# A two-part network on one core: six modulation tiles move to the first router, the scan state is laid out by position and segment, scan tables are computed between the norm's tiles

## The edit

Six of the 22 modulation tiles of the scan block (those of the last layer's first norm and its gate) are multiplied in the first router instead, while VectorE does the top-k; GpSimd finishes them. The store of x that the router issued at its start is issued by tiles in the block before it. The tokens' chunks are numbered by position in the segment first and segment second, so that the scan's inner axis is contiguous; x is loaded in that order in 8 pieces for each pair of tiles, and the block behind the scan puts the order right in its copies. Real and imaginary part go through one VectorE instruction where that is possible. The scan's tables are computed after norm tiles 3 to 6 in the first block, and the first two weight tiles are issued ahead of the small loads.

```diff
-N_MOD1 = N_MOD - N_MOD0
+N_MOD1 = 16
+N_MOD2 = N_MOD - N_MOD0 - N_MOD1
...
 block_first:
-                sp.dma_start(xa[:, 2 * q:2 * q + 2], io["x"].rearrange("b (c t) d -> (b c) t d", t=T_CH)[:, 2 * q:2 * q + 2]).then_inc(x_in[q], 16)
+                for c in range(SEG_L):
+                    sp.dma_start(xa[N_SEG * c:N_SEG * (c + 1), 2 * q:2 * q + 2],
+                                 io["x"].rearrange("b (n c t) d -> c (b n) t d", t=T_CH, c=SEG_L)[c, :, 2 * q:2 * q + 2]).then_inc(x_in[q], 16)
...
             for i in range(NT):
                 if i + 2 < NT:
                     fol.dve_var(dve, i + 2)
                 fol.dve_tile(dve, i)
                 if i + 2 < NT:
                     fol.dve_rst(dve, i + 2)
+                if i == 3:
+                    coefficients()
+                if i == 4:
+                    inputs()
+                if i == 5:
+                    powers(2, 5)
+                if i == 6:
+                    powers(5, 9)
...
 block_ssm:
-    S = cr.at(A_SS, 2, NPAIR, SCOL)
+    S = cr.at(A_SS, 2, NPAIR, SEG_L + 1, N_SEG)
...
+            def add_times(dst, s_, a, t1, t2, joined=True):
+                if joined:
+                    tt(t1, s_, a[0], ALU.mult)
+                    ln(tt(t2, s_, a[1], ALU.mult))
+                else:
+                    for r in range(2):
+                        tt(t1[:, r], s_[r], a[0], ALU.mult)
+                        last = tt(t2[:, r], s_[r], a[1], ALU.mult)
+                    ln(last)
+                tt(t1[:, 0], t1[:, 0], t2[:, 1], ALU.subtract)
+                ln(tt(t1[:, 1], t1[:, 1], t2[:, 0], ALU.add))
+                if joined:
+                    return tt(dst, dst, t1, ALU.add)
+                tt(dst[:, 0], dst[:, 0], t1[:, 0], ALU.add)
+                return tt(dst[:, 1], dst[:, 1], t1[:, 1], ALU.add)
...
                 for q in range(1, SEG_L):
-                    ln(add_times([Sg[r][:, js, :, q] for r in range(2)], [Sg[r][:, js, :, q - 1] for r in range(2)], a, t1, t2))
+                    ln(add_times(S[:, :, js, q + 1], S[:, :, js, q], a, spare[:, :, js], t2h))
...
 block_a_out:
-                nc.vector.tensor_copy(yT[:, dch].rearrange("p (c t) -> p t c", t=T_CH)[:, 4 * h:4 * h + 4],
-                                      cr.bank[v % 2][:, :].rearrange("p (t c) -> p t c", t=4)).then_inc(t_empty, 1)
+                nc.vector.tensor_copy(yT[:, dch].rearrange("p (n q t) -> p t q n", t=T_CH, q=SEG_L)[:, 4 * h:4 * h + 4],
+                                      cr.bank[v % 2][:, :].rearrange("p (t q n) -> p t q n", t=4, q=SEG_L)).then_inc(t_empty, 1)
...
 block_out (the blocks ahead of both routers):
+            if router is not None:
+                for i in range(nt):
+                    sp.wait_ge(fol.fin, i + 1)
+                    sp.dma_start(x_d[i * P:(i + 1) * P, :], Xr[:, i]).then_inc(x_st, 16)
+                sp.wait_ge(x_st, 16 * nt)
...
 block_router:
-            sp.dma_start(x_d.rearrange("(i p) d -> p i d", p=P)[:, 0:nt], Xr[:, 0:nt]).then_inc(x_st, 16)
-            sp.wait_ge(x_st, 16)
+            if l == 0:
+                for n in range(N_MOD2):
+                    sp.wait_ge(v_used, n + 1)
+                    cr.load_w(sp, cr.next_tile(W_MOD2 + n))
...
+            if l == 0:
+                for n in range(N_MOD2):
+                    cr.wait_w(pe, W_MOD2 + n)
+                    mod_matvec(cr, cs, cr.w(W_MOD2 + n), cr.bank[7], n, n == N_MOD2 - 1).then_inc(v_used, 1)
+                pe.wait_ge(v_row, 1)
+                mod_columns(cr, sel, mrow, cr.bank[2][:, 0:12 * N_MOD2], N_MOD2).then_inc(v_tr, 1)
             pe.wait_ge(tk, 1)
```

More of the change, by code:

```diff
@@ L68 @@
 W_EOUT = W_EIN + 4
-W_MOE0 = W_EOUT + 2
+W_MOD2 = W_EOUT + 2
+W_MOE0 = W_MOD2 + N_MOD2
 W_OIN = W_MOE0 + 6 * NE
@@ L404, in block_first @@
                  both(lambda k, i: hT[:, k, i * P:(i + 1) * P], lambda i: cr.gain(GS_A), lambda i: cr.shift(MC_A, V_C)), [],
-                 cr.small[:, 300:332], lambda eng, i: eng.wait_ge(x_in[i // 2], 16), junk=cr.score_view(3, 2))
+                 cr.small[:, 300:332], lambda eng, i: eng.wait_ge(x_in[i // 2], 16 * SEG_L), junk=cr.score_view(3, 2))
     NU = 32
@@ L414, in _, with load_x @@
         def _(sp):
+            def load_x(q):
+                for c in range(SEG_L):
+                    sp.dma_start(xa[N_SEG * c:N_SEG * (c + 1), 2 * q:2 * q + 2],
+                                 io["x"].rearrange("b (n c t) d -> c (b n) t d", t=T_CH, c=SEG_L)[c, :, 2 * q:2 * q + 2]).then_inc(x_in[q], 16)
+            cr.load_w(sp, 0)
+            cr.load_w(sp, 1)
             for dst, src in ((are, "a_re"), (aim, "a_im"), (ldt, "a_ldt"), (c_r, "c_re"), (b_r, "b_re"), (b_i, "b_im")):
                 sp.dma_start(dst, io[src]).then_inc(s_in, 16)
-            def load_x(q):
-                sp.dma_start(xa[:, 2 * q:2 * q + 2], io["x"].rearrange("b (c t) d -> (b c) t d", t=T_CH)[:, 2 * q:2 * q + 2]).then_inc(x_in[q], 16)
-            cr.load_w(sp, 0)
-            cr.load_w(sp, 1)
             load_x(0)
@@ L620, in _, with coefficients, inputs, powers @@
             mod_finish(cr, ln, psM[0], modb[:, 0:16], 0, 16, ((GS_A, 0, MC_A + 8, V_C),))
+            ar, ai = pw[:, :, 1], pwi_[:, :, 1]
+            bc = lambda v: v.unsqueeze(2).broadcast_to([P, NPAIR, GRP])
+            t16 = tmp9[:, :, 0, :]
+            def coefficients():
+                dve.wait_ge(s_e, 5)
+                ln(nc.vector.memset(pw[:, :, 0], 1.0))
+                ln(nc.vector.memset(pwi_[:, :, 0], 0.0))
+                ln(tt(ar, mag, cn, ALU.mult))
+                ln(tt(ai, mag, sn, ALU.mult))
+                ln(ts(nr, ar, -1.0, None, ALU.add))
+                ln(tt(cfr, nr, are, ALU.mult))
+                ln(tt(q1, ai, aim, ALU.mult))
+                ln(tt(cfr, cfr, q1, ALU.add))
+                ln(tt(cfr, cfr, den, ALU.mult))
+                ln(tt(cfi, ai, are, ALU.mult))
+                ln(tt(q1, nr, aim, ALU.mult))
+                ln(tt(cfi, cfi, q1, ALU.subtract))
+                ln(tt(cfi, cfi, den, ALU.mult))
+            def inputs():
+                ln(tt(bb_r, b_r, bc(cfr), ALU.mult))
+                ln(tt(t16, b_i, bc(cfi), ALU.mult))
+                ln(tt(bb_r, bb_r, t16, ALU.subtract))
+                ln(tt(bb_i, b_i, bc(cfr), ALU.mult))
+                ln(tt(t16, b_r, bc(cfi), ALU.mult))
+                ln(tt(bb_i, bb_i, t16, ALU.add))
+            def powers(lo, hi):
+                for t in range(lo, hi):
+                    pr, pi_ = pw[:, :, t - 1], pwi_[:, :, t - 1]
+                    ln(tt(q1, pr, ar, ALU.mult))
+                    ln(tt(q2, pi_, ai, ALU.mult))
+                    ln(tt(pw[:, :, t], q1, q2, ALU.subtract))
+                    ln(tt(q1, pr, ai, ALU.mult))
+                    ln(tt(q2, pi_, ar, ALU.mult))
+                    ln(tt(pwi_[:, :, t], q1, q2, ALU.add))
             for i in range(NT):
@@ L738, in block_ssm @@
     pw = sm[:, 300:300 + 2 * NPAIR * SEG_L].rearrange("p (r j q) -> p r j q", r=2, q=SEG_L)
-    ta, tb = cr.at(A_SS + 2 * NPAIR * SCOL, 2, 480), cr.at(A_M + 2048, 2, 512)
-    Sg = [S[:, r, :, 1:SCOL].rearrange("p j (n q) -> p j n q", q=SEG_L) for r in range(2)]
+    spare, tb = cr.at(A_V, 2, NPAIR, 9, GRP)[:, :, :, 0], cr.at(A_M + 2048, 1024)
     modb, sel, cs = mod_parts(cr)
@@ L787, in _ @@
                     to_columns(n // 8 - 1)
-            to_columns(2)
+            to_columns(1)
             for b in range(8):
@@ L803, in _ @@
                             rows = slice(64 * h, 64 * h + 64)
-                            last = nc.tensor.matmul(banks[h][:, q * P:(q + 1) * P], S[rows, r, j, 0:NCH],
+                            last = nc.tensor.matmul(banks[h][:, q * P:(q + 1) * P], S[rows, r, j, 0:SEG_L].rearrange("p q n -> p (q n)"),
                                                     V[r][rows, j, 1:9, :].rearrange("p t c -> p (t c)"),
@@ L819, in _ @@
                 act.wait_ge(b_full, j + 1)
-                nc.scalar.activation(S[:, :, j, 1:SCOL], cr.bank[j % 4][:, 0:2 * P].rearrange("p (r n) -> p r n", r=2),
+                nc.scalar.activation(S[:, :, j, 1:SEG_L + 1].rearrange("p r q n -> p r (q n)"), cr.bank[j % 4][:, 0:2 * P].rearrange("p (r n) -> p r n", r=2),
                                      ACT.Copy).then_inc(b_empty, 1)
-            for b in range(3):
+            for b in range(2):
                 row(b)
@@ L834, in _ @@
             tt = nc.vector.tensor_tensor
[L835 to L852, removed]
+            nc.vector.memset(S[:, :, :, 0, 0:1], 0.0)
+            def add_times(dst, s_, a, t1, t2, joined=True):
[13 more added lines that the diff above has]
+                return tt(dst[:, 1], dst[:, 1], t1[:, 1], ALU.add)
             ln(nc.vector.memset(pw, 0.0))
@@ L857, in _ @@
             ln(tt(pw[:, 1, :, 0], pw[:, 1, :, 0], a8i, ALU.add))
+            t1, t2 = spare[:, :, :, 0], tb[:, 0:2 * NPAIR].rearrange("p (r j) -> p r j", r=2)
+            both_r = lambda v: v.unsqueeze(1).broadcast_to([P, 2, NPAIR])
```

(74 more changed lines are left out.)

## The computation

```python
def _modulation(c, w, b, n):
    m = jax.nn.silu(c) @ w + b
    return jnp.split(m[:, None, :], n, axis=-1)

def _s5_mixer(h, w_in, log_dt, A_re, A_im, B_re, B_im, C_re, C_im, D, w_glu, b_glu, w_out):
    u, z = jnp.split(h @ w_in, 2, axis=-1)
    mag = jnp.exp(ar * dt)
    abar_r, abar_i = mag * jnp.cos(ai * dt), mag * jnp.sin(ai * dt)
    ...
    _, _, s_r, s_i = lax.associative_scan(_cplx_combine, (a_r, a_i, bu_r, bu_i), axis=1)
    y = (jnp.einsum('blgp,gcp->blgc', s_r, C_re) - jnp.einsum('blgp,gcp->blgc', s_i, C_im))
    y = jax.nn.gelu(y.reshape(bsz, L, SSM_WIDTH) + D * u)
    y = y * jax.nn.sigmoid(y @ w_glu + b_glu) * jax.nn.silu(z)
    return y @ w_out
```

## Where the time went without the edit

| | us |
|---|---|
| time before, median of 3 | 4844.03 (4843.54 to 4848.12) |
| the profiled execution's own time | 4849.16 |
| its span | 4847.3 |
| PE busy | 4442.7 (92%) |
| DVE busy | 1506.1 (31%) |
| ACT busy | 976.2 (20%) |
| POOL busy | 267.4 (6%) |

### Its profile

How to read it: one execution, slowest core, us unless ns; L and a number is a source line. 1 busy time by engine, 2 the same in 40 slices (tenths; PEclk the granted TensorE clock), 3 DMA queues, 4 the chain that set the end, 5 groups by cost and what they waited for, 6 DMA issues and landing times. The chain is left out here.

```text
span 4847.3 us, 60086 instructions
## 1 busy us (share of the span) xinstructions
PE 4442.7 (92%) x24520; PEld 2853.2 (59%) x24520; DVE 1506.1 (31%) x4011; ACT 976.2 (20%) x2107; POOL 267.4 (6%) x344
## 2 busy tenths in 40 slices
PE   7996899999999999897799999979889995999996
PEld 3442544444565554553688888865456653888885
DVE  4509222211485323743311111121235534111111
ACT  2011122111465202642100000021025531000001
POOL 0000000000121000000000100000000000000000
PEclk9998999999999999998899999989999997999998
DMA  7569301122321112102477777751150002888887
GB/s 275 216 110 384 98 33 43 65 85 85 115 105 36 44 50 77 55 15 109 165 254 257 254 266 251 256 177 57 50 163 18 19 19 96 297 319 319 310 314 255
DMA packets 122936, 741.20 MB, mean 153 GB/s; under 512 B 13200, under 2 KB 47248, under 8 KB 87296
## 3 DMA queue, kind: packets, MB, share of 16 engines
q1 hardware_dynamic: 96000, 654.83, 37.2%
q0 software_dynamic: 25840, 83.12, 5.6%
q10 hardware_dynamic: 912, 0.76, 0.1%
HBM read 653.75 MB, written 85.43 MB: 152 GB/s over the span
## 5 line engine op out<-in xcount | busy, mean ns | idle before, releaser
L365 PE MATMUL psum<-w_ring,arena 128*128 128x512 f32 (+3 forms) x2760 | 1131.6, 570 | 25.0 <-PEq L160 19.0
L2202 PEld LDWEIGHTS psum<-arena,w_ring 128*128 128x128 f32 x8192 | 1021.3, 192 | 15.3 <-issue 15.3
L2202 PE MATMUL psum<-arena,w_ring 128*128 128x160 f32 (+1 forms) x8192 | 1025.7, 288 | 4.2 <-ACT arena L2284 2.7
L365 PEld LDWEIGHTS psum<-w_ring,arena 128*128 128x128 f32 x2760 | 529.5, 194 | 581.0 <-issue 533.7
L365 PE MATMUL psum<-arena,w_ring 128*128 128x512 f32 (+1 forms) x1648 | 705.8, 586 | 2.8 <-DVE arena L298 1.6
L365 PEld LDWEIGHTS psum<-arena,w_ring 128*128 128x128 f32 x1648 | 310.6, 192 | 363.3 <-issue 359.1
L2217 PE MATMUL psum<-w_ring,arena 128*128 128x512 f32 x1024 | 450.0, 593 | 0.0
L2343 DVE TENSOR_TENSOR arena<-arena,psum 128x320 f32<-128x320 f32 (+1 forms) x128 | 58.1, 454 | 964.6 <-PE psum L2202 964.6
L1363 PE MATMUL psum<-arena 64*128 64x256 f32 (+5 forms) x1056 | 320.2, 527 | 32.0 <-PEq L160 30.4
L2217 PEld LDWEIGHTS psum<-w_ring,arena 128*128 128x128 f32 x1024 | 190.2, 191 | 214.4 <-issue 214.4
L2268 ACT ACTIVATE arena<-psum 128x320 f32<-128x320 f32 (+1 forms) x128 | 52.5, 410 | 1309.9 <-PE psum L2202 1309.9
(11 more groups left out here) (349 smaller groups left out, 2976.5 us busy)
## 6 DMA issues: line engine op xcount, KB each, us to landing
w_ring<-in_wstream SPq DMA_DIRECT2D x264, 2048.0 KB, 7.8
xn_rows<-arena POOLq DMA_DIRECT2D x18, 512.0 KB, 2.9
arena<-x_rows SPq DMA_DIRECT2D x9, 1024.0 KB, 9.1
arena<-f_rows SPq DMA_DIRECT2D x8, 1024.0 KB, 7.7
x_rows<-arena SPq DMA_DIRECT2D x1, 5120.0 KB, 14.4
arena<-in_x SPq DMA_DIRECT2D x4, 1024.0 KB, 28.8
u_T<-arena POOLq DMA_DIRECT2D x16, 256.0 KB, 2.6
z_T<-arena POOLq DMA_DIRECT2D x16, 256.0 KB, 2.8
```

Of the source, the lines that this page charges most:

```text
L365: last = cr.nc.tensor.matmul(bank_ap, l, r, start=(k == 0), stop=(k == len(pairs) - 1))
L2202: last = nc.tensor.matmul(half(bank0 + v)[:, c], w[:, k, m * P:(m + 1) * P], xT[:, k, :], start=(k == 0), stop=(k == KT - 1))
```

## On the chip

New time over old: 0.9962, so close to no change.

| | before | after |
|---|---|---|
| median, 6 runs each | 4843.78 us | 4826.09 us |
| range | 4842.49 to 4850.04 | 4825.63 to 4830.41 |
| ratio, 95% interval | | 0.9962 (0.9949 to 0.9975) |
| profiled execution, own time / span | 4849.16 / 4847.3 | 4825.84 / 4824.1 |

The kernel became 17.7 us faster (12 to 25 by the interval). Forecast was 33 us, to 4811, and the time lies above the range's end of 4824. The profiled execution of before was 5.4 us above its median, so the spans differ by more (23.2 us) than the medians.

A forecast was written before the change was run, and what follows sets the result against it. The prediction took weight-tile DMA, full at 429 GB/s, to bound the scan stage. Six tiles fewer (29.3 us) plus the table wait (3.9) gave 33 us, 4844 to 4811 us, with 4801 to 4824 in 8 of 10 cases.

The forecast's parts named there:

- Six tiles less at 4.89 us each take 29.3 us off the scan block: Scan stage, bound by streamed weight tiles: six fewer 2,097 KB tiles at 4.89 us each save 29.3 us.
- The tiles fit in the first router beside the top-k: First router: TensorE idles 36.4 us with DMA at 0 GB/s, so six tiles' 29 us of DMA fit.
- The scan's new layout only keeps the tiles' gain whole: Scan stage: the old scan would cost 3 to 4 us; the shorter scan's gain is mostly hidden, keeping the 29 us whole.
- TensorE's wait of 3.9 us for the last scan table goes: Norm stage ahead of the scan: tables move into gaps between tiles, removing TensorE's wait of 3.9 us.
- The sum had no cost in it: Whole kernel: only gains were added, 29.3 + 3.9 = 33 us, 4844 to 4811.
- the unlikely way to a slower kernel: Start and router: x in 32 pieces costs some 14 us, tiles delay the chain 29 us, ending at 4854; slower 0.03.
- The store of x buys nothing: First router: the store, now issued by tiles earlier, was already beside the top-k chain, so moving it gains nothing.

## Looking back

### Why the prediction was wrong

The main cause of the outcome: moving the six tiles out of the scan block brings 28 to 34 us, and the rest of the change gives 11 to 17 us of it back, by how the sets of runs are compared. With the tiles alone moved, the kernel took 4812.7 us against 4846.9 of the kernel before; with everything but the tiles changed, 4857.3 us against 4846.6. The forecast of 4811 us missed because it put the costs of the rest at nothing: x loaded in 32 narrow pieces (7.6 us at the start) and the store of x ahead of the barriers (5.6 us at the two gaps).

- **Six tiles less at 4.89 us each take 29.3 us off the scan block: right.** It was the step that carried the sum. The block's part up to the output products shrank by 29.2 us in the two traces, by 30.0 with the tiles alone moved, and grew by 28.1 with only the tiles put back. The medians give up to 34 us; the few us beyond the block aren't explained.
- **The tiles fit in the first router beside the top-k: right.** From the router's first transposes to the top-k's result passed 42.5 us before as well as after, with the DMA engines at 357 to 423 GB/s where they had stood still, and TensorE's idle time fell from 36.4 to 7.6 us.
- **The scan's new layout only keeps the tiles' gain whole: right, and even that was little.** The old scan was expected to hold TensorE back by 3 to 4 us, and did so by 2.1 us. VectorE's scan as a whole shrank from 124.7 to 103.0 us (before 356.1 to 480.8, after 358.7 to 461.7), nearly all of it off the path.
- **TensorE's wait of 3.9 us for the last scan table goes: right in the trace, not seen in the time.** The way from the first product to the scan block took 300.1 us against 304.9, and 297.8 to 302.6 in all kernels with the tables moved. But with the two losses below undone, the kernel took 4812.9 us, with the tiles alone moved 4812.7.
- **The sum had no cost in it: here it failed.** The prediction named x in 32 pieces of 16 partitions only as the unlikely way to a slower kernel, with 14 us at the start, and gave it no weight in the likeliest case. It cost 7.6 us at the first product (58.6 against 51.1 us); with x in four transfers again, and nothing else, the first product was back at 51.1 and the time at 4813.8 us, 12.3 less. The mechanism is the rate: while only pieces were in flight, the DMA engines were busy at a share of 1.03 but moved 193 GB/s, against 435 in the same window of before. A pair of token tiles is 1.05 MB, so 5.4 us instead of 2.4, and the first product needs two pairs: by this estimate about 6 us of the 7.6; the rest is open. The pieces also held the queue (8.0 us for the first eight, and the third weight tile was issued at 13.2 us instead of 5.4), but that alone shows no cost: with x in four transfers one weight tile held it for 5.75 us, and the first product came at 51.1 us all the same. The Trainium skill's page "SBUF — State Buffer", section "Door 1: The DMA port swizzle", says that a transfer to partitions 0 to 15 reaches 4 of the 16 ports and gets at most about 109 GB/s, and its section "Can I just issue two DMAs to hit both halves?" that two transfers aren't fused and only one transfer over all 128 partitions hits all 16 ports. By that page the pieces would have been expected slow, and the trace agrees that they are, though with 193 GB/s for many pieces in flight it shows more than the 109 for one. No run separates the few partitions of a piece from its small size (128 KB), so which of the two makes it slow is not shown.
- **"The store of x buys nothing": wrong in sign.** Issued by tiles in the block ahead, its last part has to land before the sync queue goes on to the two next weight tiles. These went out at 2245.0 us, 2.3 instead of 6.5 us before the last store of normed rows, which then landed after 11.2 instead of 7.6 us, and TensorE's transposes started 1.9 us behind that landing, in both kernels. The gap of TensorE ahead of the routers' transposes grew from 4.0 to 7.6 us and from 3.5 to 5.5 us. With the store back in the routers the gaps were 4.2 and 3.0 us and the kernel took 4818.7 us, 7.4 less than the changed one. In all eight traces the first gap is 6.8 to 7.8 us with the store by tiles and 4.0 to 4.9 without. That the landing is slow because the weight tiles share the DMA engines with it is argued from these times and was not tried by itself.
- **The rest.** The two losses undone together gave 4812.9 us, 13.2 of the 15.1 us between forecast and result, and 33.8 us under the kernel before beside it, where the sum had said 33. The single gains (12.3 and 7.4) add up to more than the joint one; the traces put 7.5 us on the start and 5.6 on the gaps, 13.1 in all, and the excess is taken for scatter. The kernels with x in four transfers leave out the reordering of the tokens that the new scan layout needs, so the 7.5 us are what this load costs and not what a usable kernel with the new layout would win back; no run tried one. The order of the small loads and of the first weight tiles was tried too: 4815.0 against 4813.8 us, no effect.

### What to carry to other kernels

A reordering that is paid for with smaller transfers has its price where DMA is the limit: compare the GB/s at a full DMA share, not the share alone. Here the change was best made in its one large part: the tiles alone gave 4812.7 us and needed neither the new load nor the new store. Before spreading a store into an earlier block, ask what stands behind it on its queue, and what the barrier at the block's end waits for. And when a change has one large part that is read well, as the tiles here, look for the small parts' costs with the same care: they took back a third or more of the gain.

### What the runs showed of the hardware

- A DMA share of 1.0 does not mean full rate. Eight transfers of 128 KB to 16 partitions each, in place of one of 1 MB to 128, gave 193 GB/s at a share of 1.03; whole transfers gave 421 to 435. Whether the 16 partitions or the 128 KB make the difference is not shown.
- The issue of DMAs on the sync queue is quick at first, 0.4 to 0.6 us for one, and can then be held for several us: the eight pieces of the first pair took 8.0 us, the next 24 took 11.1, and with x in four transfers a single weight tile took 5.75. With the DMA engines full meanwhile, that cost the start nothing.
- VectorE pays for stride. A multiplication of 256 elements from data strided by eight took 0.62 us in the kernel before, 512 elements in contiguous runs of 16 took 0.69 us after the change (L839 of before and L855 of after, below). The Trainium skill's page "SBUF — State Buffer", section "Door 1: The DMA port swizzle", says that full rate needs several accesses in one 16-byte line and that each crossing to a new line pays; the trace agrees, with about 0.8 ns for each element as an estimate from a strided and a contiguous operation of 256 in the kernel before (0.62 and 0.42 us, L839 and L843).

```profile
L1005 DVE COPY arena<-psum 128x512 f32<-128x512 f32 x12 | 11.3, 1098 | 4.2 <-PE psum L960 4.2
...
L839 DVE TENSOR_TENSOR arena<-arena,small 128x256 f32<-128x256 f32 x14 | 8.7, 621 | 0.8 <-ACT arena L820 0.3
L843 DVE TENSOR_TENSOR arena<-arena 128x256 f32<-128x256 f32 x14 | 6.0, 425 | 0.5
...
L855 DVE TENSOR_TENSOR arena<-arena,small 128x512 f32<-128x512 f32 x14 | 9.7, 691 | 0.8 <-ACT arena L835 0.4
L862 DVE TENSOR_TENSOR arena<-arena 128x256 f32<-128x256 f32 x14 | 6.0, 425 | 0.5
L1022 DVE COPY arena<-psum 128x512 f32<-128x512 f32 x16 | 14.5, 1048 | 4.7 <-PE psum L977 4.7
```

(Groups of VectorE: the first three of the kernel before, 360 to 540 us, the others of the changed kernel, 340 to 530 us; busy, mean ns of one, idle before.) The copies that put the order right behind the scan write with a stride of 64 elements and take 1.05 us, those of before with a stride of 8 took 1.10 us: between these two the length of the stride made no difference to speak of.

- The granted clock differs a little between these kernels: over the span it was 0.957 with the tiles put back (4855.1 us), 0.958 in the changed kernel (4824.1) and 0.960 with the tiles alone moved (4810.1). Whether it is a cause or a result of the differences is not shown.
